# A two-block network on one core: RWKV directions prepared apart with GpSimd, output projection split in halves, experts' first gather moved

### Which function is being tuned?

```python
# first block: x + [rwkv | gla] @ w_out, then a mixture of 32 experts, then rmsnorm
def rwkv7_mixer(p, ...):                       # 8 heads of 64, two directions
    p = p + mu * (centred_shift(p) - p)
    r, k, v, wl_f, wl_b, al_f, al_b, gl = _split(p, RWKV_SPLITS)
    w = jnp.stack([decay(w0_f, wl_f, w2_f), decay(w0_b, wl_b, w2_b)])
    a = jax.nn.sigmoid(jnp.stack([a0_f + al_f @ a2_f, a0_b + al_b @ a2_b]))
    g = jax.nn.sigmoid(gl) @ g2
    kk = heads(k * k_k)
    kk = kk / jnp.maximum(jnp.sqrt(jnp.sum(kk * kk, axis=-1, keepdims=True)), 1e-12)
    k_dir = k * (1.0 + (a - 1.0) * k_a)
    b = kk * heads(a)
    y = rwkv7_bidir_scan(rh, heads(w), heads(k_dir), vh, kk, b)   # sum of both directions
    y = (y - mean) * lax.rsqrt(var + RWKV_GN_EPS)                 # per head
    y = y.reshape(...) * ln_w + ln_b
    bonus = jnp.sum(rh * heads(k_dir[0] + k_dir[1]) * r_k, axis=-1, keepdims=True) * vh
    return (y + bonus.reshape(y.shape)) * g
...
x = first_block(x, ...)      # ends in rmsnorm(x, ln_f_w)
# second block: attention layer (begins with a norm), dense FFN, S5 layer, mixture of 8 experts
```

### What does the change do?

The second direction gets its own buffers (in weight slots 0 and 2 and in `hT`), and GpSimd, which did nothing in this stage, makes its operands while the first direction is being solved. GpSimd also takes some of the first direction's products. On VectorE the first direction's sums stand ahead of the reciprocal of the key norm, and three of the eight shifts stand behind its operands. Gate and bonus are computed during the second solve and folded by GpSimd into a gain and an added term. The GLA half of the output projection is done during the end of the second direction; head norm, transpose and the other half go by token tile. `w_out`'s two tiles are loaded later than before, since their slots now hold operands.

```diff
 # SyncE
-            load("o0", a["w_out"][0], S_, rw_item(7))
-            load("o1", a["w_out"][1])
...
+            load("o0", a["w_out"][0], S_, S_.at["rw1_tr"] + 5)
+            load("o1", a["w_out"][1], v_emptied, V.at["rw1_r"] + 2)
...
-            sp.wait_ge(v_filled, V.at["wout"] + 4)
+            sp.wait_ge(wout_filled, 4)
 # TensorE
+            pe.wait_ge(rw_ops, 1)
             for t in range(TT):
+                operands(0, t)
+            pe.wait_ge(rw_side, 1)
+            local(0, 0)
+            values()
+            local(0, 1)
+            lora(1)
+            solved(0)
+            pe.wait_ge(rw_side, 2)
+            states(0, lambda i: operands(1, i))
+            for t in range(TT):
+                local(1, t)
+            gates()
+            other_half()
+            solved(1)
+            states(1, lambda i: mixed_half(0, 0, range(4 + 2 * i, 6 + 2 * i)))
+            for t, c in ((1, 0), (0, 1), (1, 1)):
+                mixed_half(t, c, range(4, 8))
+            for t in range(TT):
+                pe.wait_ge(tile_mixed, t + 1)
+                b = V.claim(pe, V.at["mixT"] + t)
                 for k in range(4):
...
+                    last = nc.tensor.transpose(b[:, k * P:k * P + P], xn[:, t, k * P:k * P + P], ident)
+                last.then_inc(V.filled, 1)
+                V.landed(pe, V.at["mixT"] + t)
+                for c in range(2):
+                    mixed_half(t, c, range(4)).then_inc(wout.filled, 1)
-            out_proj(("o0", "o1"), V.at["wout"])
 # GpSimd, first direction
+            S_.landed(pool, S_.at["rw0_lora"] + 3)
+            pool.wait_ge(shifted, 3)
+            keys(0, kds[:, :, :])
+            pool.sem_inc(rw_kd, 1)
+            pool.wait_ge(cum_exp, 1)
+            mul(BKh[:, 1], BKh[:, 0], kds[:, :, :]).then_inc(rw_kd, 1)
+            mul(BK[:, 1], BK[:, 0], kds[:, :, :]).then_inc(rw_kd, 1)
+            pool.wait_ge(shifted, 5)
+            own(mul(AR[:, :, :, 1, :], AR[:, :, :, 1, :], by_tile(pT[:, 0:4, :])))
+            pool.wait_ge(rw_kd, 3)
+            own.settle()
+            pool.sem_inc(rw_side, 1)
 # GpSimd, second direction: two differences, keys, kds, a*kk, six products
+            pool.wait_ge(rw_summed, 8)
...
+            own(gps.tensor_tensor(BKd[1][:, 1], c, w, ALU.subtract))
...
+            pool.sem_inc(cum, 1)
+            keys(1, w)
+            own(gps.tensor_tensor(kds[:, :, :], kds[:, :, :], w, ALU.add))
+            pool.wait_ge(rw_ops, 1)
+            do(mul(a_, a_, kk[:, :, :]))
+            pool.wait_ge(cum_exp, 2)
+            own(mul(ARd[1][:, :, :, 0, :], ARd[1][:, :, :, 0, :], by_tile(kk[:, :, :])))
...
+            own(mul(BKhd[1][:, 0], BKhd[1][:, 0], a_))
+            own.settle()
+            pool.sem_inc(rw_side, 1)
 # VectorE, the end: centred (mean), spreads (variance), finished (root, scale, gain, term) by tile
+            centred(0)
+            spreads(0)
+            centred(1)
+            finished(0)
+            spreads(1)
+            finished(1)
```

```diff
+                if x is moe1:
+                    gather_quad(0)
+                else:
+                    for k in mix2.gathers(-1):
+                        gather_mixed(k)
+                either(pe, x, True, dense, *sparse)
...
+            if inline:
+                with eng.If(flag < 1):
                     packed(x)
+                with eng.Else():
+                    rest()
...
-            norm("lnf", x_sb)
-            signal(tt(x_sb[:, :, :], x_sb[:, :, :], tiled(row("lnf"), TT), ALU.mult), mixed, 3)
-            norm("att")
+            for t in range(TT):
+                do(tt(scaled[:, t, :], x_sb[:, t, :], row("lnf"), ALU.mult))
+                own(vec.tensor_tensor_reduce(out=xn[:, t, :], in0=scaled[:, t, :], in1=scaled[:, t, :],
...
+            root("halves", st[:, 32:36], st[:, 36:40])
```

More of the change, by code:

```diff
@@ L425, in block_kernel @@
             + [(f"rw{d}_{n}", c) for d in range(DIRS) for n, c in (("l", 8), ("inv", len(inv_at)), ("g", 2), ("r", 2), ("o", 2), ("s", 2), ("y", 2))]
-            + [("bonus", 1), ("gate", 2), ("mixT", 4), ("wout", 4), ("ln2", 4), ("route1", 1), ("rank1", 1),
+            + [("mixT", 2), ("ln2", 4), ("route1", 1), ("rank1", 1),
                ("att", 4), ("lat", 2), ("q_up", 4), ("kv_up", 4), ("wout2", 4),
@@ L431, in block_kernel @@
             ("gl_g", 1), ("gl_qk", 2), ("gl_v", 2), ("gl0_kt", 1), ("gl1_kt", 1), ("gl_og", 2),
-            ("rw_k", 3), ("rw0_lora", 4), ("rw_rest", 5), ("rw0_tr", 6), ("vt", 2), ("rw0_v", 2), ("rw0_tam", 4), ("rw0_h", 2)]
-            + [(f"rw1_{n}", c) for n, c in (("lora", 4), ("tr", 6), ("v", 2), ("tam", 4), ("h", 2))]
+            ("rw_k", 3), ("rw0_lora", 4), ("rw_rest", 5), ("rw0_tr", 6), ("vt", 2), ("rw1_lora", 4), ("rw0_v", 2), ("rw0_tam", 4), ("rw0_h", 2)]
+            + [(f"rw1_{n}", c) for n, c in (("tr", 6), ("gate", 2), ("mixg", 2), ("bonus", 1), ("v", 2), ("tam", 4), ("h", 2))]
             + [("lat", 2), ("sqk", 4), ("sv0", 1), ("headsT", 8), ("sv1", 1)]
@@ L636, in rw_item, with either, rest @@
             return S_.at["rw_k"] + i if i < 3 else S_.at["rw_rest"] + i - 3
+        def either(eng, x, inline, dense, packed, gathered=None):
+            def rest():
+                if gathered is None:
+                    dense(x)
+                    return
+                with eng.If(flag > 1):
+                    dense(x)
+                with eng.Else():
+                    gathered(x)
+            eng.wait_ge(route_known, 1 if x is moe1 else 2)
+            flag = eng.value_load(over[0:1, 0:1], min_val=0, max_val=2)
+            if inline:
+                with eng.If(flag < 1):
+                    packed(x)
+                with eng.Else():
+                    rest()
+            else:
+                with eng.If(flag > 0):
+                    rest()
+                with eng.Else():
+                    packed(x)
         def pair_item(kind, hp):
@@ L933, in _ @@
                 rw_project(i)
[L936 to L941, removed]
-                for t in range(TT):
[L943 to L979, removed]
@@ new lines, in _, with operands, products @@
+            half = [slice(64 * c, 64 * c + 64) for c in range(2)]
+            def operands(d, t):
+                for j in range(3):
+                    b = S_.claim(pe, S_.at[f"rw{d}_tr"] + 3 * t + j)
+                    for k in range(4):
+                        src = ARd[d][:, k, t, 0, :] if j == 0 else BKhd[d][:, j - 1, k, t * P:t * P + P]
+                        last = nc.tensor.transpose(b[:, k * P:k * P + P], src, ident)
+                    last.then_inc(S_.filled, 1)
+            def products(d, n, t, e, i):
+                b = V.claim(pe, n)
+                for k in range(4):
+                    for c in range(2):
+                        tk = slice(t * P + 64 * c, t * P + 64 * c + 64)
+                        last = mm(b[half[c], k * P:k * P + P].rearrange("p (a b) -> p a b", a=2),
+                                  BKd[d][half[e], i, k, tk], ARd[d][half[e], k, t, :, half[c]])
+                last.then_inc(V.filled, 1)
@@ new lines, in local @@
+            def local(d, t):
+                n = V.at[f"rw{d}_l"] + 4 * t
+                for e in range(2):
+                    b = V.claim(pe, n + e)
+                    for k in range(4):
+                        for c in range(2):
+                            tk = slice(t * P + 64 * c, t * P + 64 * c + 64)
+                            last = mm(b[half[c], k * 64:k * 64 + 64], ARd[d][half[e], k, t, 0, half[c]],
+                                      BKd[d][half[e], 0, k, tk])
+                    last.then_inc(V.filled, 1)
+                for e in range(2):
+                    products(d, n + 2 + e, t, e, 0)
@@ L981, in _, with values, solved @@
+            def values():
+                pe.wait_ge(shifted, 7)
+                for t in range(TT):
+                    b = S_.claim(pe, S_.at["vt"] + t)
+                    for k in range(4):
+                        last = nc.tensor.transpose(b[:, k * P:k * P + P], pT[:, 8 + k, t * P:t * P + P], ident)
+                    last.then_inc(S_.filled, 1)
+            def solved(d):
                 base = V.at[f"rw{d}_inv"]
@@ L1006, in _ @@
                     if l < NLEV:
[L1007 to L1014, removed]
+                        products(d, base + inv_at["mq", l], (l - 2) // 2, (l - 2) % 2, 1)
                     if l == NLEV - 1:
+                        if d:
+                            bonus()
                         if d == 0:
@@ L1067, in _, with gates, other_half, bonus @@
                     last.then_inc(V.filled, 1)
+            def gates():
+                pe.wait_ge(gate_in, 16)
+                pe.wait_ge(lora_act, 2)
+                for t in range(TT):
+                    b = S_.claim(pe, S_.at["rw1_gate"] + t)
+                    mm(b[:, :], pT[:, 14, t * P:t * P + P], g2[:, :]).then_inc(S_.filled, 1)
+            def other_half():
+                for j in range(2):
```

(167 more changed lines are left out.)

308 lines of the change are left out of this document (150 added, 158 removed).

### What does the profiler show before the change?

How to read it: one execution, slowest core, us unless ns; L and a number is a source line. 1 busy time by engine, 2 the same in 40 slices (tenths; PEclk the granted TensorE clock), 3 DMA queues, 4 the chain that set the end, 5 groups by cost and what they waited for, 6 DMA issues and landing times.

```text
span 2335.9 us, 29072 instructions
## 1 busy us (share of the span) xinstructions
PE 1995.0 (85%) x12678; PEld 1047.2 (45%) x12678; DVE 756.8 (32%) x1482; ACT 251.7 (11%) x434; POOL 21.2 (1%) x20
## 2 busy tenths in 40 slices
PE   8976884777666759789999897799999999999988
PEld 5766843222222216457776664434334323233322
DVE  4485543433333345511235283101101111121102
ACT  2222100111111111601000001000000000000000
POOL 0000000000000000000000030000000000000000
PEclk9988876877788769999999998799999999999999
DMA  6220006999999991134333100899999999999996
GB/s 244 82 78 3 3 1 256 431 430 431 431 431 430 430 394 58 76 126 171 153 118 134 72 1 1 347 431 419 395 407 404 397 431 430 431 426 430 430 430 254
DMA packets 50982, 645.15 MB, mean 276 GB/s; under 512 B 8192, under 2 KB 10496, under 8 KB 12064
## 3 DMA queue, kind: packets, MB, share of 16 engines
q1 hardware_dynamic: 50848, 643.17, 65.8%
HBM read 642.10 MB, written 1.05 MB: 275 GB/s over the span
## 4 chain that ended last, share of the span: by engine, by line
PE 71%; DMA 12%; DVE 10%; issue 4%; ACT 1%; DVEq 0%; SPq 0%; POOLq 0%; POOL 0%; ACTq 0%
PE ps L785 69%; DMA slot<-in_moe_w_up 12%; DVE xn L2072 1%; PE ps L1351 1%; DVE hT L2076 1%; DVE xn L2113 1%; DVE sca L2072 1%; DVE dense_part L3095 1%; PE ps L794 0%; DVE x_sb L2079 0%; PE ps L947 0%; DVE BK L2072 0%; DVE xn L2076 0%; DVE hT L2072 0%; PE ps L1482 0%
## 5 line engine op out<-in xcount | busy, mean ns | idle before, releaser
L785 PE MATMUL ps<-slot,xgT 128*32 128x512 f32 (+2 forms) x2368 | 409.4, 674 | 76.2 <-issue 39.9
L785 PE MATMUL ps<-hT,slot 128*128 128x256 f32 (+1 forms) x1408 | 311.0, 383 | 2.9 <-DVE hT L2076 2.9
L785 PEld LDWEIGHTS ps<-hT,slot 128*128 128x128 f32 (+1 forms) x1408 | 268.5, 191 | 46.9 <-issue 4.9
L785 PEld LDWEIGHTS ps<-slot,xgT 128*32 128x32 f32 (+2 forms) x2368 | 130.4, 133 | 347.3 <-issue 322.1
L785 PE MATMUL ps<-slot,xgh 128*64 128x512 f32 x1120 | 256.9, 601 | 3.8 <-DVE x_sb L2079 2.2
L785 PE MATMUL ps<-slot,hTs 128*64 128x512 f32 (+2 forms) x1232 | 253.5, 596 | 0.9 <-DVE hTs L2614 0.9
L785 PEld LDWEIGHTS ps<-slot,hTs 128*64 128x64 f32 (+2 forms) x1232 | 80.4, 132 | 166.6 <-issue 166.6
L785 PE MATMUL ps<-slot,hT 128*128 128x512 f32 (+1 forms) x320 | 139.1, 594 | 4.1 <-ACT hT L1779 2.3
L785 PEld LDWEIGHTS ps<-slot,xgh 128*64 128x64 f32 x1120 | 77.0, 138 | 145.9 <-issue 136.1
L785 PE MATMUL ps<-slot,hTq 128*32 128x512 f32 x512 | 93.1, 861 | 25.8 <-issue 25.4
L2072 DVE TENSOR_TENSOR hsb<-ps,sgx 64x512 f32<-64x512 f32 (+2 forms) x56 | 38.8, 694 | 232.8 <-ACT sgx L1779 141.9
(11 more groups left out here) (372 smaller groups left out, 1712.6 us busy)
## 6 DMA issues: line engine op xcount, KB each, us to landing
slot<-in_moe_w_gate SPq DMA_DIRECT2D x88, 2048.0 KB, 15.2
slot<-in_moe_w_up SPq DMA_DIRECT2D x88, 2048.0 KB, 17.1
slot<-in_moe_w_down SPq DMA_DIRECT2D x88, 2048.0 KB, 18.4
slot<-in_dffn_w_gate SPq DMA_DIRECT2D x7, 2048.0 KB, 7.7
slot<-in_dffn_w_up SPq DMA_DIRECT2D x7, 2048.0 KB, 12.2
slot<-in_dffn_w_down SPq DMA_DIRECT2D x7, 2048.0 KB, 7.9
slot<-in_w_in_tiles SPq DMA_DIRECT2D x6, 2048.0 KB, 8.5
slot<-in_att_w_in SPq DMA_DIRECT2D x3, 2048.0 KB, 11.8
```

The source lines that it names most:

```text
L785: return nc.tensor.matmul(o, l, r, start=start, stop=stop)
```

### How long did it take before?

| | before |
|---|---|
| time, median of three | 2338.9 us |
| the profiled execution: its own time, span | 2338.0 us, 2335.9 us |
| TensorE busy, mean granted clock | 1995.0 us (85%), 0.914 |
| VectorE, ScalarE, GpSimd busy | 756.8, 251.7, 21.2 us |
| DMA, mean over the span | 276 GB/s |
| 200:250 us: TensorE, VectorE busy; DMA share | 27.35, 32.01 us; 0.01 |
| 300:350 us: TensorE, VectorE busy; DMA share | 39.27, 22.00 us; 0.00 |
| 350:400 us: TensorE, VectorE busy; DMA share | 22.51, 15.85 us; 0.63 |
| 500:600 us: TensorE, VectorE busy; DMA share | 73.16, 34.89 us; 1.01 |

### What was predicted before the run?

A serial VectorE and TensorE chain, with the DMA idle, was taken as the bound where the change acts. Savings of 9, 22, 30, 8, 5 and 2 make 76 us, less 4 kept back: 2338.9 - 72, about 2267 us, between 2247 and 2289.

### What happened to the run time?

The kernel now needs 2.7% less time.

| | before | after |
|---|---|---|
| time, median of the timed runs | 2340.15 us | 2278.51 us |
| ratio to before, 95% interval | | 0.9732 [0.9709, 0.9755] |
| the profiled execution: its own time, span | 2338.0, 2335.9 us | 2276.7, 2275.0 us |
| TensorE busy, mean granted clock | 1995.0 us, 0.914 | 1985.2 us, 0.928 |
| VectorE, ScalarE, GpSimd busy | 756.8, 251.7, 21.2 us | 732.9, 256.8, 75.8 us |

The change took 61.6 us off. To find where, the same event is looked up in both traces, and the start before minus the start after is what has been gained up to there. A direction's first masked product is VectorE's first reading of its local products, with a constant mask, and begins the solve; its last sums are VectorE's last additions to its result, y.

The account below looks back on a forecast made before the run.

Parts of the forecast that it names:

- Where it acts: Ahead of the experts' weight stream: a serial VectorE and TensorE chain sets the pace, DMA idle; the program loses what it loses.
- some 9 us: First direction: about seven products of 128x1024 or their like leave VectorE's chain, at 1.22 us each, some 9 us.
- 22 us saved: Between the directions: of 28 us, about 6 stay for transposes and last sums, as GpSimd's operations fit beside the first solve.
- 4 back for engines in each other's way: Whole change: 4 us of the 76 us summed savings kept back for engines in each other's way.
- 23 us left, 30 saved: Last products to projection's end, 53 us: VectorE's 13, then a tile's transposes, copy and eight products, about 8; 30 saved.
- about 8: Routing to first expert: gathering ahead and falling through the branch saves about 8 us, as the DMA stands still then.
- The joined norms and the second mixture, 5 and 2: Joined norms and second mixture: savings of 5 us and 2 us.
- the forecast's 72 us: Whole kernel: 76 us of summed savings with 4 kept back, taken from 2338.9 us.

### Why was the prediction right in kind, and where its sizes were off?

**What the time came from.** The kernel went from 2340.15 to 2278.51 us, 61.6 us less, because the serial chain of VectorE and TensorE ahead of the experts' weight stream got shorter. The gain is 45.1 us at the end of the output projection and 55.3 us at the first expert's first product, and it stays there while the weights stream. The largest single source is the second direction's operands, made by GpSimd beside the first direction's solve: with them back on VectorE after the first direction, and their transposes behind them, the kernel took 2300.8 us, 22.3 us more. The half of the projection that is done ahead is worth 13.6 us (2292.1 without it). The first choice and gather ahead of the branch are worth 4.7 us in the time (2283.2 without), 6.3 at the first expert. These three runs cover some 41 of the 61.6 us, if their prices add up; the rest (the new order on VectorE, the norm by tile without bonus and gate, the joined norms) is read from the traces and was not tried by itself.

**Where it acts: right.** The forecast was that the chain of VectorE and TensorE sets the pace there and that what it loses the program loses. The 55.3 us were kept to the end of the first stream, and 61.8 reached the last VectorE instruction.

**The first direction, "some 9 us": the size came out right by luck, the reason was wrong.** The first masked product, with which VectorE begins the solve, came 8.2 us earlier, counted from the start of the RWKV stage. The forecast gave this to products that leave VectorE for GpSimd. With all of them back on VectorE the time was 2278.7 us, no different, and that product came even 1.1 us earlier. What GpSimd took over, 6.3 us of VectorE's work, came back as 6.7 us of waiting: a VectorE operation with both operands in SBUF took 3.25 us instead of 1.22 when a GpSimd product was running, and ended 1.09 us after it. The gain must then come from the order of the rest, and the traces show where. Before the change VectorE stood idle for 4.99 us ahead of a shift that stands before the reciprocal, waiting for ScalarE:

```profile
115.90 0.69 DVE L2072 TENSOR_TENSOR xn<-raw 128x512 f32<-128x512 f32 x1 [4.99 <-ACT raw L1779]
```

Now the first direction's sums (a scan of 2.44 us and two operations of 1.22) are made in that time, and one more of the shifts stands behind the operands, where VectorE waits for TensorE's transposes. The old order was not put back by itself.

**The second direction, 22 us saved: right, for the reason given.** The forecast was that GpSimd makes the second direction's operands beside the first solve, and that some 6 of the 28 us between the directions are left, for transposes and last sums. The gap closed by 26.4 us, as the transposes went into the first direction's scan, where they cost 2.9 us (twice 1.46). GpSimd's operations took 2.36 us a product, near the 2.6 estimated, and fitted beside the first solve with room: its last product ended at 183.1, the scan that waits for it began after 200. They cost VectorE nothing there. In the solve VectorE's operations have one operand in PSUM, and they took 0.69 us each with GpSimd at work, as before the change.

**"4 back for engines in each other's way": the largest miss.** The forecast kept back 4 us for this; the traces show 14.6 given back. The gain fell from 8.5 to 3.3 us between the first direction's first masked product and its last sums, and from 29.7 to 20.2 in the second's. New work was threaded into the two solves and scans, and there TensorE and VectorE wait for each other, so it stands on the chain. In the first direction this is work of the second that had to go somewhere: its running sums ahead of the solve (a scan of 2.44 us on VectorE behind a wait of 0.83) and the transposes between the scan's products. In the second direction it is, against the kernel before, the bonus' VectorE products (1.7 us), its 16 small TensorE products at the solve's fifth level (2.5 us), a masked product that took 2.66 instead of 0.69 us behind GpSimd's gain product (2.0), a longer start of the solve at half of TensorE's clock (1.1) and the projection's products between the scan's (3.3); one product of 1.2 us left VectorE for GpSimd there. With bonus and gain product moved out of the solve, between the two directions' last sums it took 64.4 us instead of 71.9, and the kernel 2269.5 us. Without any of the projection ahead, 2.2 of the 3.3 us were won back.

**The end, "23 us left, 30 saved": too large by 5.** In the traces 24.8 us were saved: from the last sums to the last addition it is 26.9 us instead of 51.8. The forecast put one tile's transposes, copy and eight products (about 8 us) behind VectorE's 13; that makes 21, and it doesn't say what the other 2 of its 23 are. VectorE took 13.3, but TensorE sets the end: it was at the half done ahead until 292.10, 1.6 us after the first tile's norm, and then both tiles' eight products, 7.1 us each, stand behind one another with a transpose and a copy ahead of each.

**Gather and branch, "about 8": 10.3 measured, and either part alone gives much of it.** The forecast named both, the gather issued ahead of the branch and the usual path without a jump. With the jump put back and the gather still ahead the time was 2277.9 us, no difference; from the routing flag to the end of the first expert's first products it was 13.7 us against 12.0, and 22.9 before the change. With the gather back behind the branch and no jump it was 18.4. The old layout's second nested branch is gone in both, and what it cost was not tried by itself. VectorE's delay behind the branch is not gone: it stood idle for 5.5 us there with the gather behind the branch, and for 5.1 before the change. With the gather ahead the delay lies beside it.

**The joined norms and the second mixture, 5 and 2:** 3.4 and 3.3 us in the traces. In the second mixture TensorE now stands idle for 4.75 us between the gather and the first product, released by the weights' DMA, so an earlier gather alone would bring nothing more there.

**Together** the forecast's 72 us became 61.8 in the traces: 10.6 less as more was given back, 5.2 less at the end, 1.6 less at the joined norms and 0.8 less in the first direction; 4.4 more in the gap between the directions, 2.3 more on the way to the first expert and 1.3 more in the second mixture. That the time came within 12 us of the forecast is in part luck, since these errors offset each other.

### What carries over to other kernels?

Work that is moved into another engine's shade is free only where that stretch is bound by one engine and the new work sits on another; in a ping-pong of two engines every inserted piece is on the chain, so price it at its full duration, or put it into the gap where an engine idles before the ping-pong begins. Before giving VectorE work to GpSimd, look at what VectorE does meanwhile: here it cost nothing beside operations with one operand in PSUM, and beside operations with both operands in SBUF it was paid back in full. A long start-up delay, like a branch, is best covered by issuing the next known work ahead of it.

### What did the runs show of the hardware?

In the first direction's preparation VectorE operations with both operands in SBUF and GpSimd products ran one after the other: the four of VectorE took 2.18, 2.72, 3.25 and 2.92 us instead of 1.22, 0.69, 1.22 and 1.22, and were back at 1.2, 0.7, 1.2 and 1.2 with GpSimd idle. The Trainium skill states this in "SBUF — State Buffer", section "Who interferes with whom": a VectorE instruction with two inputs in SBUF contends with a GpSimd instruction that reads SBUF, for a pair of ports that one of them holds as an exclusive lock. The trace agrees, and it shows the other half too: VectorE's operations with one operand in PSUM kept their 0.69 us.

After the branch on the routing result VectorE stood idle for 5.1 us before the change and 5.5 with the gather behind the branch, waiting for nothing that the profile shows. The Trainium skill says in "Runtime: NRT & Kernel Launch", section "Instruction fetch mechanics", that a taken branch out of the prefetched window has to wait for its code. The idle time fits that; no run here shows the fetch itself.

TensorE began the second solve at a granted clock of 0.50 (1.2 GHz) after standing idle for 2.0 of 4 us, and at 1.00 (2.4 GHz) when 16 small products filled that time.
